# Another order of the first loads and of the first norm, value and key work in a hybrid attention block

**Trace summary.** How to read it: one execution, slowest core, us unless ns; L and a number is a source line. 1 busy time by engine, 2 the same in 40 slices (tenths; PEclk the granted TensorE clock), 3 DMA queues, 4 the chain that set the end, 5 groups by cost and what they waited for, 6 DMA issues and landing times.

```text
span 3825.8 us, 50315 instructions; the slowest of 8 cores (3805.6 to 3825.8 us)
## 1 busy us (share of the span) xinstructions
PE 3710.5 (97%) x18688; PEld 1722.7 (45%) x18688; DVE 1199.8 (31%) x1919; ACT 964.5 (25%) x2028; POOL 753.0 (20%) x756
## 2 busy tenths in 40 slices
PE   5999899999999999999999999999999999999998
PEld 3444444444444444444444444444444444444443
DVE  4477534422301111011116774434223111110003
ACT  2455433423200000011115554334241000000000
POOL 2233333432100000000002323334311010100000
PEclk8999999999999999999999999999999999999999
DMA  9545265449976666478683442664398778763565
GB/s 132 80 53 77 27 94 75 54 77 175 153 89 78 77 75 80 68 123 146 115 118 52 64 63 34 94 94 60 61 211 141 122 115 130 108 84 64 116 120 157
DMA packets 426417, 368.85 MB, mean 96 GB/s; under 512 B 13728, under 2 KB 378272, under 8 KB 426048
## 3 DMA queue, kind: packets, MB, share of 16 engines
q0 software_dynamic: 373856, 268.58, 52.9%
q1 hardware_dynamic: 52320, 97.06, 9.4%
HBM read 586.78 MB, written 47.38 MB: 166 GB/s over the span
## 4 chain that ended last, share of the span: by engine, by line
PE 92%; DMA 5%; DVE 2%; issue 1%; ACT 0%; POOL 0%; DVEq 0%; SPq 0%; POOLq 0%; ACTq 0%
PE ps L368 81%; PE psS L368 8%; DMA wsl<-w_d 1%; DMA xn<-x 1%; DMA hd<-hw 1%; DMA xnr<-x 1%; PE ps L703 1%; PE psS L506 1%; DMA hw<-x 0%; PE psS L868 0%; DVE a_sd L686 0%; DVE a_sel L665 0%; DMA hd<-hsl 0%; DVE a_sm L668 0%; ACT a_P L373 0%
## 5 line engine op out<-in xcount | busy, mean ns | idle before, releaser
L368 PE MATMUL ps<-X,wsl 128*128 128x512 bf16 x8832 | 1941.4, 380 | 2.6 <-DVE X L376 2.6
L368 PEld LDWEIGHTS ps<-X,wsl 128*128 128x128 bf16 x8832 | 853.9, 98 | 1044.3 <-issue 43.1
L368 PE MATMUL ps<-wsl,X 128*128 128x512 bf16 (+1 forms) x3328 | 730.0, 375 | 2.0 <-DMA wsl<-w_in 2.0
L368 PEld LDWEIGHTS ps<-wsl,X 128*128 128x128 bf16 x3328 | 325.2, 99 | 357.0 <-issue 9.4
L376 DVE TENSOR_TENSOR ffT<-ps,silu 128x512 bf16<-128x512 f32 x176 | 121.7, 692 | 1051.2 <-PE ps L368 1051.2
L368 PE MATMUL ps<-wsl,ffT 128*128 128x512 bf16 x1716 | 382.8, 382 | 6.0 <-DMA wsl<-w_d 5.0
L373 ACT ACTIVATE silu<-ps 128x512 bf16<-128x512 f32 x176 | 105.1, 597 | 1101.8 <-PE ps L368 1101.8
L368 PEld LDWEIGHTS ps<-wsl,ffT 128*128 128x128 bf16 x1716 | 168.0, 98 | 207.7 <-issue 12.6
L368 PE MATMUL psS<-wsl,ffT 128*128 128x512 bf16 x1100 | 246.1, 381 | 3.8 <-DMA wsl<-w_d 3.8
L349 POOL DMA_DIRECT2D wsl<-w_g x44 | 51.2, 1164 | 955.0 <-PE ps L368 954.4
L368 PE MATMUL ps<-wsl,mT 128*128 128x512 bf16 x1024 | 225.9, 380 | 0.0
(11 more groups left out here) (164 smaller groups left out, 2512.3 us busy)
## 6 DMA issues: line engine op xcount, KB each, us to landing
wsl<-w_in POOLq DMA_DIRECT2D x40, 2048.0 KB, 20.1
wsl<-w_g POOLq DMA_DIRECT2D x44, 1024.0 KB, 12.6
wsl<-w_u POOLq DMA_DIRECT2D x44, 1024.0 KB, 18.2
wsl<-w_d POOLq DMA_DIRECT2D x16, 1920.0 KB, 16.3
hsl<-hd SPq DMA_DIRECT2D x96, 256.0 KB, 7.2
wsl<-w_in POOLq DMA_DIRECT2D x20, 1024.0 KB, 14.8
hw<-x SPq DMA_DIRECT2D x64, 256.0 KB, 10.0
wsl<-w_out POOLq DMA_DIRECT2D x8, 2048.0 KB, 26.3
```

The costliest lines, as they stand in the source:

```text
L368: ins = e.matmul(o_, lhsT=l_, rhs=r_, start=s0, stop=s1)
```

**Starting point.**

| what | value |
|---|---|
| time, median of 3 runs | 3824.05 us (3817.86 to 3828.62) |
| the profiled execution | 3827.35 us |
| its span, slowest core | 3825.8 us (cores: 3805.6 to 3825.8) |
| TensorE (PE) busy | 3710.5 us, 97% |
| VectorE (DVE), ScalarE (ACT), GpSimd (POOL) busy | 31%, 25%, 20% |
| chain that ended last | PE 92%, DMA 5%, DVE 2%, issue 1% |
| PE busy in the first 1/40 of the span (0 to 95.6 us) | 5 tenths |

**Reference program.**

```python
u = rmsnorm(x, norm1_w)
aq, ak, av, gq, gk, gv, g_lr, g_r, gate_a, gate_b = split(u @ w_in)
attn_o = sliding_window_attention(aq, ak, av, sinks)      # window 128, 32 query, 4 key/value heads
log_a = log_sigmoid(g_lr @ gla_gate_w2 + gla_gate_b) / 16 # g_lr is 16 wide
gla_o = rmsnorm(gated_linear_attention(gq, gk, gv, log_a)) * silu(g_r)
h = x + (sigmoid(gate_a) * attn_o + sigmoid(gate_b) * gla_o) @ w_out
v2 = rmsnorm(h, norm2_w)
h = h + (silu(v2 @ w_ffn_gate) * (v2 @ w_ffn_up)) @ w_ffn_down
out = rmsnorm(h, final_norm_w)
```

**Change tried.** At the start the DMA queue is filled in another order: x tiles 0 and 1, the value and gate weights, x tiles 2 and 3, the key weights, x tiles 4 to 7; the next two weight slots are issued after the squares of tiles 0 and 1. The norm of the first half runs as a software pipeline through the value groups: the square of tile t+2, then scale and transposes of tile t+1, then the value group of tile t. The square of tile 6 and the transposes of tile 5 stand ahead of the first two key groups. The gate pieces are made from a ScalarE copy, on GpSimd in place of VectorE, with four buffers in place of two, and their transpose comes one tick later. A small activation early in the program precedes the first square. `scanm` is set on GpSimd, after the keys. The changed functions serve both halves; the norm pipeline and the load order are for the first half alone.

```diff
-    gst = [alloc("gst", [96], BF16, at=M0 + 68 * KB + 256 * j) for j in range(2)]
-    gr = [alloc("gr", [2, 64], F32, at=M0 + 69 * KB + 512 * j) for j in range(2)]
+    gst = [alloc("gst", [96], BF16, at=M0 + 68 * KB + 256 * j) for j in range(4)]
+    gr = [alloc("gr", [2, 64], F32, at=M0 + 69 * KB + 512 * j) for j in range(4)]
...
-    xn0 = [alloc("xn0", [D], BF16, at=M0 + 4 * KB * j) for j in range(9)]
+    xn0 = [alloc("xn0", [D], BF16, at=M0 + o_ * KB) for o_ in (0, 4, 12, 16, 20, 24, 28, 32)]
...
+    memset("dve", pconst.ap, -0.5, ["pconst"])
+    act(ssb.ap[:, 0:1], pconst.ap[:, 0:1], AF.Square, ["pconst"], [("ss", 0, 0)])
...
-    memset("dve", pconst.ap[:, 0:1], -0.5, ["pconst"])
...
     def glr_tr(t):
         yield
+        yield
         b = bank("s")
-        st_ = gst[t % 2]
+        st_ = gst[t % 4]
...
-    def kv_stage(half, tb, vslot, slot):
-        for t in range(tb * 4, tb * 4 + 4):
-            def evv(b, t=t):
-                copy("act", vT.ap[:, t, :], ps[b][:, 0:256], [("ps", b)], vT.k(t, t + 1))
-                st_, r_ = gst[t % 2], gr[t % 2]
-                z = ps[b][:, 256:272]
-                copy("dve", st_.ap[:, 0:48].rearrange("p (a b) -> p a b", a=3),
-                     z.unsqueeze(1).to_broadcast([128, 3, 16]), [("ps", b)], st_.all)
-                tt("dve", r_.ap[:, 0, 0:16], z, st_.ap[:, 0:16], ALU.subtract, [("ps", b)] + st_.all, r_.all)
...
-            grp_tok(vslot, 0, 272, t, evv)
-            tick()
+    def v_group(t, vslot):
+        def evv(b):
+            st_, r_ = gst[t % 4], gr[t % 4]
+            z, r1 = r_.ap[:, 0, 0:16], r_.ap[:, 1, 0:16]
+            zk, rk = r_.k(0, 1), r_.k(1, 2)
+            copy("act", z, ps[b][:, 256:272], [("ps", b)], zk)
+            copy("act", vT.ap[:, t, :], ps[b][:, 0:256], [("ps", b)], vT.k(t, t + 1))
+            copy("pool", st_.ap[:, 0:48].rearrange("p (a b) -> p a b", a=3), z.unsqueeze(1).to_broadcast([128, 3, 16]),
+                 zk, st_.all)
+            tt("pool", r1, z, st_.ap[:, 0:16], ALU.subtract, zk + st_.all, rk)
+            copy("pool", st_.ap[:, 48:80].rearrange("p (a b) -> p a b", a=2), r1.unsqueeze(1).to_broadcast([128, 2, 16]),
+                 rk, st_.all)
+            tt("pool", z, r1, st_.ap[:, 48:64], ALU.subtract, rk + st_.all, zk)
+            copy("pool", st_.ap[:, 80:96], z, zk, st_.all)
+            par.append(glr_tr(t))
+        grp_tok(vslot, 0, 272, t, evv)
+        tick()
+
+    def k_groups(tb, slot):
         for kp in range(2):
...
-    for t in range(4):
+    n1g = [norm1_tile(0, t, xn0[t]) for t in range(NTL)]
+
+    def norm_step(t, n=1):
+        if t < NTL:
+            for _ in range(n):
+                next(n1g[t])
+
+    for t in (0, 1):
         norm1_load(0, t, xn0[t])
     issue_load()
+    for t in (2, 3):
+        norm1_load(0, t, xn0[t])
     issue_load()
     for t in range(4, 8):
         norm1_load(0, t, xn0[t])
-    issue_load()
-    issue_load()
-    for t in range(4):
-        for _ in norm1_tile(0, t, xn0[t]):
-            pass
...
-        if half == 0:
-            def n1b():
-                for t in range(4, 8):
-                    for _ in norm1_tile(0, t, xn0[t]):
-                        yield
-            side_q.append(n1b())
...
-        memset("dve", scanm.ap, 1.0, scanm.all)
-        memset("dve", scanm.ap.rearrange("p (a b) -> p a b", a=4)[:, :, 0:1], 0.0, scanm.all)
         vsl, ksl = take(), take()
-        kv_stage(half, 0, vsl, ksl)
-        drain(side_q)
+        if half == 0:
+            norm_step(0)
+            norm_step(1)
+            issue_load()
+            issue_load()
+            norm_step(0, 2)
+        for tb in range(2):
+            for t in range(tb * 4, tb * 4 + 4):
+                if half == 0 and t != 4:
+                    norm_step(t + 2)
+                    norm_step(t + 1, 2)
+                v_group(t, vsl)
+            if half == 0 and tb == 0:
+                norm_step(6)
+                norm_step(5, 2)
+            k_groups(tb, ksl)
+        memset("pool", scanm.ap, 1.0, scanm.all)
+        memset("pool", scanm.ap.rearrange("p (a b) -> p a b", a=4)[:, :, 0:1], 0.0, scanm.all)
...
-        kv_stage(half, 1, vsl, ksl)
```

**Estimate beforehand.** TensorE is busy from 87 us, so the arrival of x and TensorE's work order bound the first 90 us: 47.1 + 33 gives 80 us, 10 us less, plus under 1 us in the second half; 3814 us, range 3804 to 3823.

**After the run.** The kernel needs nearly the same time, 0.37% less.

The changed kernel took 3811.29 us (median of 20 runs), against 3824.98 us for the kernel before, measured again beside it (20 runs). The ratio is 0.9963, with a 95% interval of 0.9950 to 0.9976: 14 us faster, by the interval 9 to 19 us. Six of the 20 executions of either kernel took 3876 us or more (with the change, at a lower granted clock on one die); they are left out of the ratio, though not of the medians.

The account below looks back on a forecast made before the run.

Parts of the forecast that it names:

- x arrives at the same time: First half: tile 4 of x still lands at 43.3 us, since the bytes ahead of it in the GpSimd queue are only reordered.
- The work behind it: First half, TensorE from tile 4 on: transposes, value, key and gate work of 33 us from 47.1, ending at 80 us.
- Why TensorE stood still before: First half: waits of 6.3 and 2.1 us before tiles 6 and 7's transposes, their squares behind key evictions on ScalarE.
- What makes the gain: First half: each square one or two groups ahead, 10 us less; gate pieces leave VectorE, lag hides GpSimd's slower chain.
- In the second half this brings under 1 us: Second half: gate pieces off VectorE and two steps of lag were to gain under 1 us.
- The other side: First half: late x tile holds back banks, stops TensorE, some 10 us and more: 3826 us; slower by over 0.3%: 0.04.

**Why the prediction was right, and where it was not.**

**The cause.** The kernel became 14 us faster (ratio 0.9963, 0.9950 to 0.9976) at two places, one in each half. In the first half the value and key stage ended at 79.6 us in place of 89.2: on the slowest core TensorE's two waits behind tile 4, 8.4 us together, fell to 2.9, and its clock between 60 and 80 us rose from 0.66 to 1.00, with the norm of each tile put one or two matmul groups ahead and VectorE freed of the gate pieces. That the second is needed is shown: with the pieces back on VectorE the stage ended at 91.5 us. That the new norm order is needed too is argued from the trace of before, where tile 6's square stood behind the key evictions, and not shown: the pieces on GpSimd under the old order were not run. In the second half the stage took 30.3 us in place of 36.3, and that is the second step of lag alone: with it as the only change to the kernel before, the second stage took 30.4 us and the first ended at 89.1.

**x arrives at the same time: right.** The prediction kept 43.3 us for tile 4 of x, since the bytes ahead of it are only reordered. Over 8 cores its square began at 42.8 us before and 42.7 after. With the old order of loads put back into the changed kernel the stage ended at 80.6 us, 1.0 us later than with the new order, but tile 4's square began 1.0 us later too, which is within the scatter of x between runs.

**The work behind it: right in sum.** The prediction counted 33 us of TensorE work from tile 4 on and an end at 80 us; measured were 32.7 us on the slowest core and an end at 79.6 us on average, a gain of 9.6 us for the 10 forecast. The parts lie elsewhere by a little, and that they cancel is luck: waits of 1.15 and 1.71 us remained, which the sum had at nothing, and the groups behind the first restart ran faster than counted (3.26 us for the first value group against 3.8, 0.9 us for tile 5's transposes against 1.9). The sum also let TensorE restart at 47.1 us, 0.9 earlier than before, without a reason; over 8 cores it restarted 0.4 us earlier (46.9 for 47.4).

**Why TensorE stood still before: half right.** The prediction put both waits, 6.3 us before tile 6's transposes and 2.1 before tile 7's, down to squares that sit behind the key evictions on ScalarE. Tile 6's square did: it began at 63.53 us, right behind the last of them. Tile 7's had ended by 67.4 us; its scale began only at 70.86, behind VectorE's evictions of tile 6's transposes. The wait of 1.15 us that remained is of this second kind: tile 6's square had ended at 54.7 us, and its scale stood behind key evictions on VectorE until 62.15.

**What makes the gain: named, but not weighed.** The prediction gave the 10 us to the order of the squares and said of the gate pieces only that they leave VectorE. With the pieces put back on VectorE alone, under the new order, the stage ended at 91.5 us; with pieces and lag both put back, at 93.1 us, later than in the kernel before. The five piece operations then stand before the next scale in VectorE's program and wait for the value group just made, so TensorE waits 2.7 to 3.9 us before the sets of transposes (core 1). The new order pays only with the pieces elsewhere.

**"In the second half this brings under 1 us": wrong.** It brought 6.0 us, and this is the term of the sum that was mis-sized. The prediction gave no working for it, and the second half's stage was not looked at; in the first half the one wait for gate pieces between value groups was 0.18 us. In the second half the first copy to glrS, the buffer of the transposed gate pieces, must wait for the last store of the half before, out of a buffer with which it shares bytes: issued at 1944.11 us, it let the copy begin at 1951.12, with two evictions of value groups behind it on ScalarE. TensorE stood 2.15 to 4.88 us on the eight cores, and on seven of them the next key group ran slower, 5.30 us in place of 3.62 on core 0. With glrS moved to free bytes and nothing else changed that wait was gone and the stage took 32.5 us: 3.8 of the 6.0 us are the store's. The rest is mostly lag one's own: a wait of 1.2 us before tile 4's gate transpose, which stayed with glrS moved and is gone with two steps of lag. With the second step of lag the copy still waits (1.55 us on core 0 of the changed kernel), but the third tile's eviction goes ahead of it, and its pieces are ready in time.

**The other side did not come.** Squares taken in order on ScalarE did hold back an eviction (on one core value group 2's until 44.8 us, behind tile 4's square), but TensorE had to wait for tile 4 in any case. The time of 3811 us against 3814 forecast is 10 + 6 us of stage gain, not 10 + 1, with scatter in the rest of the program of the size of the difference. The prediction held it likelier (0.59) that the change stays within 0.3% than that it brings more (0.37); measured were 0.37% (0.24 to 0.50), and without the second place the time would have been near 3817 us, still in the range of 3804 to 3823.

**What to carry to other kernels.**

An engine's program order is part of every dependency: before work is moved ahead, list what stands before it on each engine it uses, and move short work that depends on the newest result to an engine with nothing urgent behind it. Look at each place where a changed function runs, not only at the one for which it was changed. A wait whose named releaser was long done is a question about shared bytes: look for a buffer at the same address with a store still in flight.

**What was not expected of the hardware.**

The store of 256 KB to HBM held its buffer for 7.0 us before the change (issued at 1944.11, copy released at 1951.12) and 6.65 us after (1918.60 to 1925.25), both on core 0; on the other cores before it was 6.9 to 9.7 us. The median of the 44 such stores of that core, from issue to landing, is 2.5 us. This one was issued right behind three loads of weights (1937.41, 1940.63 and 1943.65 us), while the DMA moved 180 GB/s. That the loads slowed it is likely and not shown. The Trainium skill, "DMA: Bandwidth & Descriptors", section "Anatomy of one DMA — SWDGE (gpsimd) path", says that a DMA's fixed cost is mostly the wait for the target memory's confirmation, and longest when the target is HBM. It puts that cost at about 2 us, for a queue other than this store's. The 7.0 us hold the moving of the bytes as well, and no run here takes the two apart.

A wait of 2 us cost nearly 4: the windows of core 0 around it, in the kernel before,

```profile
1940.00:1950.00 10.00, 9.81 (x74) 6.84 (x73) 3.07 (x13) 1.47 (x4) 2.29 (x2) 1.00 1.28 180
1950.00:1960.00 10.00, 7.84 (x35) 3.52 (x33) 2.51 (x11) 1.59 (x6) 0.00 (x0) 0.83 1.04 135
```

show the granted clock at 1.00 before the wait of 2.16 us and 0.83 in the stretch that holds it, a mean of full speed (2.4 GHz) and half (1.2 GHz); over the key group behind it alone (1953.4 to 1958.6 us) it was 0.67, and the group lost 1.7 us (5.30 for 3.62). It is not so every time: on core 5 a wait of 2.23 us at the same place was followed by a key group of 3.61 us, and the waits of 1.15 and 1.71 us that the change leaves in the first half by value groups of 2.02 us, at full speed. The Trainium skill, "TensorE: Matmul & The Clock Gate", section "HAM oscillation — how this bites in real kernels", describes the loss in another kernel, with longer pauses: a wait between bursts of matmuls is paid again as slow matmuls behind it. The trace agrees, here on seven of eight cores, after waits of 2.15 to 4.88 us.

GpSimd's five piece operations of one tile ran from 1919.92 to 1921.55 us, 1.6 us, where VectorE's took 1.3 us (1945.53 to 1946.85): on tiles of 16 to 48 columns the two engines hardly differ (0.20 to 0.23 us an operation against 0.17 to 0.21). There is one exception. When a scale of 0.75 us ran on VectorE, the GpSimd subtraction that began during it took 0.65 to 0.68 us in place of 0.22, and ended just behind the scale: three times on each of the eight cores in the first half of the changed kernel. Core 3, in order of time:

```profile
46.25 0.75 DVE L384 TENSOR_SCALAR xn<-xn,stat 128x2048 bf16<-128x2048 bf16 x1 [5.51 <-POOL gst L394]
46.39 0.68 POOL L376 TENSOR_TENSOR gr<-gr,gst 128x16 f32<-128x16 f32 x1
```
